# Input load and first RMSNorm per block of 512 tokens, rope tables later in ScalarE's order

## What was changed

The positions are loaded ahead of x. x is loaded as 32 pieces of 128 x 512 (256 KB each), token block by token block, in place of 8 pieces of 128 x 2048. The weights of the first group wait for the last piece of the first block. Squares, sums, roots and scalings are listed block by block, with 8 buffers of 512 columns for the squares in the place of 2 of 2048, and behind the angle arithmetic. The two Sin operations come in ScalarE's order behind the second block.

```diff
-    for c in range(8):
-        add("sp", lambda e, c=c: e.dma_start(out=xall[c], in_=xT[c * 128:(c + 1) * 128, :]),
-            writes=[("xall", c)], dma_sem="xa%d" % c)
-        if c == 1:
-            add("sp", lambda e: e.dma_start(out=posi, in_=posr), writes=["fs0"], dma_sem="xst0")
-    load_qkv(0, after=[("xall", 7)])
-    for c in range(8):
-        rms_pass1(c, xall[c], ("xall", c), 0)
+    add("sp", lambda e: e.dma_start(out=posi, in_=posr), writes=["fs0"], dma_sem="xst0")
+    for tb in range(NT):
+        tok = slice(tb * TB, (tb + 1) * TB)
+        for c in range(8):
+            add("sp", lambda e, c=c, tok=tok: e.dma_start(out=xall[c][:, tok], in_=xT[c * 128:(c + 1) * 128, tok]),
+                writes=[("xall", c, tb)], dma_sem="xa%d_%d" % (c, tb))
+        if tb == 0:
+            load_qkv(0, after=[("xall", 7, 0)])
     rstd1 = fv(A_DEN, 2048)
-    rms_rstd(rstd1, 0)
+    sq8 = sb.rearrange("p (a t) -> p a t", a=8)
...
-    add("act", lambda e: e.activation(out=stab, in_=angk, func=AF.Sin), reads=["fs1"], writes=["stab"])
+    deferred_sin = [lambda: add("act", lambda e: e.activation(out=stab, in_=angk, func=AF.Sin), reads=["fs1"], writes=["stab"])]
...
-    add("act", lambda e: e.activation(out=ctab, in_=ang, func=AF.Sin), reads=["ang"], writes=["ctab"])
+    deferred_sin.append(lambda: add("act", lambda e: e.activation(out=ctab, in_=ang, func=AF.Sin), reads=["ang"], writes=["ctab"]))
+    for tb in range(NT):
+        tok = slice(tb * TB, (tb + 1) * TB)
+        for c in range(8):
+            slot = (tb * 8 + c) % 8
+            add("act", lambda e, c=c, tok=tok, slot=slot: e.activation(out=sq8[:, slot, :], in_=xall[c][:, tok], func=AF.Square),
+                reads=[("xall", c, tb)], writes=[("sq8", slot)])
+            add("pe", lambda e, c=c, tb=tb, slot=slot: e.matmul(psb[tb], lhsT=ones_m, rhs=sq8[:, slot, :], start=(c == 0), stop=(c == 7)),
+                reads=[("sq8", slot), "cm"], writes=[("ps", tb)])
+        add("act", lambda e, tb=tb, tok=tok: e.activation(out=rstd1[:, tok], in_=psb[tb], func=AF.Ln, bias=cf[:, 0:1], scale=1.0 / D),
+            reads=[("ps", tb), "cf"], writes=[("rstd", tb)])
+        add("act", lambda e, tb=tb, tok=tok: e.activation(out=rstd1[:, tok], in_=rstd1[:, tok], func=AF.Exp, scale=-0.5),
+            reads=[("rstd", tb)], writes=[("rstd", tb)])
+        for c in range(8):
+            add("dve", lambda e, c=c, tok=tok: e.scalar_tensor_tensor(out=hT[:, c, tok], in0=xall[c][:, tok],
+                                                                      scalar=vecs[:, V_N1W + c:V_N1W + c + 1], in1=rstd1[:, tok],
+                                                                      op0=ALU.mult, op1=ALU.mult),
+                reads=[("xall", c, tb), "vecs", ("rstd", tb)], writes=[("hT", c, tb)])
+        if tb == 1:
+            for f_ in deferred_sin:
+                f_()
     chk("P0s", stab)
     chk("P0c", ctab)
-    rms_pass2_tb(xall, [("xall", c) for c in range(8)], hT, V_N1W, "hT", rstd1)
     add("pool", lambda e: e.memset(den, 0.0), writes=["den"] + [("rstd", tb) for tb in range(NT)])
-    add("pool", lambda e: e.memset(acc, 0.0), writes=["acc"] + [("xall", c) for c in range(4)])
+    add("pool", lambda e: e.memset(acc, 0.0), writes=["acc"] + [("xall", c, tb) for c in range(4) for tb in range(NT)])
```

## The program it belongs to

```python
h = rmsnorm(x, norm1_w)                       # x: (8, 2048, 1024) float32
proj = h @ w_in                               # q, k, v (24 heads of 64 each), conv_in, gates
q = partial_rope(rmsnorm(q, q_norm_w), cos, sin)   # cos, sin of positions * inv_freq
k = partial_rope(rmsnorm(k, k_norm_w), cos, sin)
# three groups of 8 heads: banded attention at dilations 1, 4, 16, mixed by their lse -> y_a
# u = a * sigmoid(b); depthwise conv of width 31; layernorm; silu; projection -> y_b
x = x + (g_a * y_a + g_b * y_b) @ w_out
x = x + (silu(gt) * up) @ w_ffn_out           # gt, up = rmsnorm(x) @ w_ffn_in

def rmsnorm(t, w): return t * rsqrt(mean(t * t, -1) + 1e-6) * w
```

## The kernel as it stood

| | before |
|---|---|
| time, median of 2 | 1642.54 us (1642.41 to 1642.68) |
| profiled execution | 1647.4 us |
| its span, slowest core (cores 1630.0 to 1645.8) | 1645.8 us |
| PE busy | 1474.4 us (90%) |
| DVE busy | 581.7 us (35%) |
| ACT busy | 534.8 us (32%) |
| POOL busy | 358.8 us (22%) |
| mean granted TensorE clock, cores 0 to 7 | 0.927 to 0.951 |

### Its profile

The page is one execution under the profiler, slowest core; times in us unless marked ns, Lnnn a source line. Parts: engine busy times, 40 slices in busy tenths (PEclk is TensorE's granted clock), DMA queues, the critical chain, the costliest instruction groups (busy, mean ns, idle before and its releaser), DMA issues.

```text
span 1645.8 us, 21754 instructions; the slowest of 8 cores (1630.0 to 1645.8 us)
## 1 busy us (share of the span) xinstructions
PE 1474.4 (90%) x7528; PEld 649.2 (39%) x7528; DVE 581.7 (35%) x757; ACT 534.8 (32%) x859; POOL 358.8 (22%) x358
## 2 busy tenths in 40 slices
PE   3798999768998769898996999959699999999998
PEld 0133444324443325443442344424244444444443
DVE  4776113662126652224123222213622231233224
ACT  4565445553446533311346322212311001100110
POOL 0466002662004650100123233210010001000100
PEclk9887889898999979999996899979799999999999
DMA  8400201003001021000003232037062106210504
GB/s 257 70 1 12 41 2 26 1 1 52 1 1 27 0 31 22 1 1 0 0 1 40 41 41 34 1 77 205 0 90 39 26 1 90 39 26 1 77 14 204
DMA packets 24298, 65.66 MB, mean 40 GB/s; under 512 B 2688, under 2 KB 4736, under 8 KB 20608
## 3 DMA queue, kind: packets, MB, share of 16 engines
q0 software_dynamic: 20448, 37.71, 16.0%
q1 hardware_dynamic: 3744, 26.57, 4.5%
HBM read 93.58 MB, written 8.39 MB: 62 GB/s over the span
## 4 chain that ended last, share of the span: by engine, by line
PE 80%; issue 6%; DVE 6%; ACT 3%; DMA 3%; POOL 2%; SPq 0%; DVEq 0%; ACTq 0%; POOLq 0%
PE ps_all L876 9%; PE ps_all L862 9%; PE ps_all L858 9%; PE ps_all L372 7%; PE ps_all L664 7%; PE ps_all L513 7%; PE ps_all L818 4%; PE ps_all L781 3%; PE ps_all L785 3%; PE ps_all L570 3%; PE ps_all L543 3%; PE ps_all L579 3%; DVE arena L282 2%; PE ps_all L553 2%; DMA arena<-xT 2%
## 5 line engine op out<-in xcount | busy, mean ns | idle before, releaser
L372 PE MATMUL ps_all<-arena 128*128 128x512 bf16 x768 | 212.9, 420 | 4.4 <-DVE arena L282 2.9
L858 PE MATMUL ps_all<-arena 128*128 128x512 bf16 x704 | 171.4, 383 | 4.8 <-DVE arena L282 4.3
L862 PE MATMUL ps_all<-arena 128*128 128x512 bf16 x704 | 168.7, 383 | 5.5 <-DVE arena L867 5.5
L865 ACT ACTIVATE arena<-ps_all 128x512 f32<-128x512 f32 x88 | 52.5, 597 | 369.8 <-PE ps_all L858 359.7
L876 PE MATMUL ps_all<-arena 128*128 128x512 bf16 x704 | 152.6, 379 | 0.0
L867 DVE TENSOR_TENSOR arena<-ps_all,arena 128x512 bf16<-128x512 f32 x88 | 60.9, 692 | 239.3 <-PE ps_all L862 239.2
L587 DVE TENSOR_TENSOR arena<-ps_all,arena 128x512 f32<-128x512 f32 x48 | 45.2, 941 | 252.3 <-PE ps_all L570 237.4
L559 ACT ACTIVATE arena<-ps_all 128x512 bf16<-128x512 f32 (+2 forms) x212 | 103.6, 491 | 77.6 <-PE ps_all L553 75.9
L372 PEld LDWEIGHTS ps_all<-arena 128*128 128x128 bf16 x768 | 79.5, 104 | 116.5 <-issue 62.0
L513 PE MATMUL ps_all<-arena 128*128 128x512 bf16 (+1 forms) x424 | 118.2, 429 | 0.0
L664 PE MATMUL ps_all<-arena 128*128 128x512 bf16 x496 | 112.4, 385 | 6.0 <-DVE arena L650 6.0
(11 more groups left out here) (109 smaller groups left out, 1797.0 us busy)
## 6 DMA issues: line engine op xcount, KB each, us to landing
arena<-xT SPq DMA_DIRECT2D x16, 1024.0 KB, 10.8
arena<-w_in_c POOLq DMA_DIRECT2D x48, 256.0 KB, 7.6
arena<-w_fi POOLq DMA_DIRECT2D x44, 256.0 KB, 4.9
outT<-arena SPq DMA_DIRECT2D x8, 1024.0 KB, 3.9
arena<-w_fo POOLq DMA_DIRECT2D x22, 256.0 KB, 10.8
arena<-w_v POOLq DMA_DIRECT2D x3, 1024.0 KB, 10.8
arena<-w_out_c POOLq DMA_DIRECT2D x8, 256.0 KB, 9.1
arena<-posr SPq DMA_DIRECT2D x1, 1024.0 KB, 18.0
```

The costliest lines, as they stand in the source:

```text
L372: add("pe", lambda e, j=j, kc=kc, tb=tb, A=A: e.matmul(A, lhsT=wsl[:, j, kc, :], rhs=hT[:, kc, tb * TB:(tb + 1) * TB], start=(kc == 0), st ...
L858: add("pe", lambda e, kc=kc, tok=tok, GT=GT, sg_=sg_: e.matmul(GT, lhsT=wsl[:, sg_, kc, :], rhs=hT[:, kc, tok], start=(kc == 0), stop=(kc ...
L862: add("pe", lambda e, kc=kc, tok=tok, UP=UP, sg_=sg_: e.matmul(UP, lhsT=wsl[:, sg_ + 1, kc, :], rhs=hT[:, kc, tok], start=(kc == 0), stop= ...
```

## A guess before measuring

The prediction took one chain to bound the kernel: x lands, DVE scales the norm, POOL clears acc, steady QKV begins. The last scaling ends near 60 us, 4 us earlier: 1642.5 - 4 = 1638.5 us, range 1629 to 1646.

## On the chip

Run time stayed within half a per cent, up by 0.46%.

The changed kernel takes 1.0046 times the time of the kernel before, 95% interval [1.0031, 1.0061], which on 1642.5 us is 7.6 us more, 1650.1 us. (The medians of all runs are 1656.75 against 1648.28 us; both hold runs slowed by a lower clock on one half of the chip, which the ratio leaves out.) The profiled execution took 1655.47 us, its slowest core 1653.9 us.

The account below looks back on a forecast made before the run.

Parts of the forecast that it names:

- What sets the end: Start of kernel: x lands, DVE scales, POOL's 6.9 us MEMSET holds L417; the whole kernel shortens by what the last scaling gains.
- x gets about half of the engines or a little more. Its last block should land near 52 us: DMA engines shared by x and early weights: x's last block lands near 52 us, not 38.
- of about the same size: DMA queues: the weights' packets were taken to be about as large as the 2 KB packets of x's quarter rows.
- together end near 58 us: DMA engines: no byte is saved, so x and weights still finish near 58 us in all.
- start of the sharing: DMA: weights wait only for the first token block, near 16 us, then share the engines with the rest of x.
- The forecast's own bad side: DMA: x gets only a third of the engines, lands at 59 us or later, scalings end at 67 us, kernel 1646 us.
- squares, root and eight scalings then add 8 us: After x's last block lands: this work adds 8 us, so the last scaling ends near 60 us, 4 us earlier.
- mostly in idle time: ScalarE: two further table loads, 1.28 us each, were expected to lie mostly where the engine idles.
- The most there was to win: DVE: angles end near 31 us, 32 scalings end near 51 us if x is there; at most 13 us gained.
- put at 0.6 us: DVE: each of the 32 scalings was taken to last about 0.6 us.

## Afterwards

### Why the prediction was wrong

The forecast was 1638.5 us, 4 us faster, with at most 1646; it came out 7.6 us slower (ratio 1.0046 [1.0031, 1.0061], about 1650.1 us).

**Main cause.** The weights of the first head group now start once the first quarter of x has landed, and take the DMA engines from the rest of x. With those weights put back behind the last piece of x, and all else of the change kept, the kernel takes 0.9953 of the time before, 7.7 us less. The early weights thus cost about 15.3 us and turn a gain into a loss. The other way round, the old kernel with nothing changed but an early start of these weights (after 2 of its 8 MB of x) takes 1.0063, 10.3 us more.

**What sets the end was read rightly.** The forecast said that GpSimd's large MEMSET, behind VectorE's last scaling, holds what follows, so that the whole kernel moves by as much as that scaling. The traces of seven kernels agree, one profiled execution of each; the starts are the means of eight cores, and the time is the ratio times 1642.5 us:

| kernel | MEMSET starts, us | against before | kernel against before |
|---|---|---|---|
| before | 66.5 | | |
| the change | 74.5 | +8.0 | +7.6 |
| old kernel, early weights | 76.5 | +10.0 | +10.3 |
| the change, Sin last | 72.2 | +5.7 | +5.6 |
| the change, weights behind block 2 | 59.8 | -6.7 | -7.7 |
| the change, weights behind all of x | 60.0 | -6.5 | -7.7 |
| the same, Sin last | 55.2 | -11.3 | -12.0 |

No run moves the MEMSET apart from the last scaling; that TensorE waits for the one behind the other is read from the chain of each trace.

**The step that failed: "x gets about half of the engines or a little more. Its last block should land near 52 us".** x got less, and landed at about 62.4 us. From 32 to 40 us the changed kernel sent 482 packets of x and 480 of the weights, but those of x took less time each and held 43.2% of the engines' time against 64.0% (the shares overlap a little); from 40 to 50 us it was 34.4% against 71.7%. x moved 0.88 MB in 8 us, after 1.94 MB in the 8 us before. The forecast took the weights' packets to be "of about the same size". For a third of the weights' bytes that is wrong: w_v has rows of 8 KB, and from 48 to 52 us 90 of its packets moved 0.63 MB in 89.9% of the engines' time, while 92 of x moved 0.17 MB. ScalarE stood waiting for two pieces of block 2 around that time, 4.7 and 2.1 us, until 57.3 us (blocks of 512 tokens, counted from 0). An estimate from these rows: 128 packets of w_v over 16 engines at 0.64 us each (0.899 x 16 x 4 us / 90) are 5 us that x had to let by; no run moved w_v alone.

The forecast also let x and the weights together end near 58 us, since no byte is saved, and x 6 us ahead of the end. They ended at 62.4 us, and x came last: w_v landed at 56.5. That rows of 2 KB are slower was put at nothing. With the weights late, where x had the engines to itself, x moved at 279 GB/s from 24 to 32 us against 345 GB/s for the rows of 8 KB before. The forecast's start of the sharing was off as well: the first block was down, and the weights were let in, at 24.3 us and not near 16.

In the old kernel with early weights the turns were the same, 243 packets to 241 from 32 to 40 us, but each row of x held four times the tokens: x moved 1.74 MB in these 8 us and was down at 49.1 us, before most of w_v came. The change thus did two things that harm each other: it cut x into rows of 2 KB, and it let the weights in while three quarters of x were waited for. The Trainium skill, page "DMA: Bandwidth & Descriptors", section "Queues, rings and completion order", says that an engine goes round the queues with work and changes only at the end of a packet; bytes then don't enter into whose turn it is. This case's traces agree, with 482 to 480 and 243 to 241; they show equal counts, and not how many of the profile's packets are sent in one turn.

**The forecast's own bad side came true, and its price was too low.** It said that x might get only a third of the engines, land at 59 us or later and end the scalings at 67 us, 1646 us in all. x had about that share from 40 to 50 us, less for some us behind that, and landed at 62.4. With the forecast's own 8 us behind that, the last scaling would have ended at 70.4 us, 6 us later than before, which is already beyond the 1646 us.

**A second step was mis-sized: "squares, root and eight scalings then add 8 us".** They added 11, from 62.4 to 73.4 us. The wait that ended last was for block 2, at 57.3 us. ScalarE works in order, so block 3's eight squares (from 61.4 us, with no wait between them) stood behind block 2's root, and block 3's root and scalings (68.0 to 73.4 us) behind those. A table load of 1.28 us, which the Sin between the blocks brings, lay in this chain too; the forecast had it "mostly in idle time". Where ScalarE had caught up, the 8 us are right: with the weights let in behind block 2, they took 8.4, from 51.0 to 59.4 us. Of the 13.4 us between the forecast end of the scalings (60) and the measured one, the late landing is thus 10.4 and this step 3.0.

**The most there was to win was read well.** The forecast put the last scaling near 51 us if x were there, 13 us less. With the weights behind all of x and Sin behind all blocks it ends at 53.7 us and the kernel takes 0.9927 [0.9903, 0.9951], 12.0 us less. Most of the 2.7 us between 51 and 53.7 are in the scalings, which were put at 0.6 us: 32 of them took 21.3 us before, 0.67 us each. With Sin where the change has it, it ends at 59.4 us: Sin and its table load hold ScalarE from 34.9 to 39.8 us while x for block 2 has largely come. So Sin between the blocks is not the cause of the loss; with early weights, moving Sin last left 17.0 of VectorE's 19.0 us of waiting. But it takes about 5 us of the gain once the weights are put right (4.3 by the times, whose intervals overlap, 4.8 by the start of the MEMSET). The Trainium skill, page "ScalarE: Activation LUTs", section "What ACT_TABLE_LOAD costs", gives 1283 ns for the load and a drain of about 1380 ns with it for every switch. The load agrees with the 1.28 us here; the drain doesn't show: with Sin last the load began at 48.27 us, 0.02 us after the Exp ahead of it.

**The small pieces alone cost x 8 us and the kernel nothing.** With the weights late the last piece was down by 46.5 us instead of 38.4; the kernel was faster all the same, since block 0 could be scaled at 31.6 us and not at 42.9. That start needed both halves of the change: in the kernel before, VectorE's angles ended at 42.2 us, which the positions sent first moved to 31.9, and the first root was ready 0.7 us later, which the order by blocks moved ahead. No run has one without the other.

**What stays open.** In the runs with late weights the kernel gains 7.7 us where the MEMSET moves 6.5 or 6.7; the means of cores and the time of the slowest one are not the same measure, and the remainder was not looked into. How much of the 15.3 us is due to w_v and its long rows is estimated and not measured; the run to make lets in the other weights early and w_v behind all of x.

### What to carry to other kernels

A prefetch that may start earlier is free only where the transfers that are waited for are through, or nearly; ask, for every gate that is moved, which bytes are still on the way and who waits for them. When two queues are busy, count packets, and look at each transfer's rows and not at their mean: whoever's packets take longer gets the larger part. Cutting a critical load into short rows and letting another load with long ones in beside it cost the most here. Pipelining a load with the work on it pays (7.7 us, and 12.0 with ScalarE's order put right), provided that the load has the engines to itself for most of its way; with the weights let in behind the third of the four blocks the gain was the same 7.7 us.

### What the runs showed of the hardware

- Where both DMA queues had work over a long stretch, they sent equal counts of packets, whatever their size: 886 of the weights to 883 of x from 32 to 48 us in the changed kernel, 1012 to 1012 from 28 to 48 us with Sin last, 614 to 613 from 26 to 46 us with rows of 8 KB for x.
- With the engines 97% and 99% busy in this load alone, rows of 2 KB came at 279 GB/s and rows of 8 KB at 345 GB/s (24 to 32 us, weights behind all of x, and the kernel before).
- Pieces that are issued in order overlap widely. GpSimd's wait for block 2's last piece ended at 41.0 us in one run, when only 399 packets of block 3's 1152 were left, and yet the last of these was waited for until 51.0 us.
- SyncE could not issue its 32 transfers at once. In the changed kernel one issue took 0.42 us at the least and 10.03 us at the most, and the last began at 42.8 us.
